# Inputs by feature, constant products in ten waits, interleaved rounding, one unit of gate columns and adjacent halves in a two-block transformer kernel

### What does this kernel compute?

```python
# first block
h = x @ w_in[l]                                   # 2048 x 13080
... # four mixers: sparse attention, gated recurrence, pooling, spatial gating
mem_n = layer_norm(mem, mem_ln_g, mem_ln_b)
x = layer_norm(DEEPNORM_ALPHA * x + mixed, ...)
xa = cross_attention(x, mem_n, ...)
x = layer_norm(DEEPNORM_ALPHA * x + xa, ...)
ff = conv_ffn(x, ffn_in[l], ffn_conv_w[l], ffn_conv_b[l], ffn_out[l])
x = layer_norm(DEEPNORM_ALPHA * x + ff, ...)
# sparse attention compresses keys and values with small weights
tb = t[:, blk] + pos[None, None, :, None, :]      # pos is nsa_cmp_pos (2, 32, 64)
jnp.einsum('bclgd,lde->bcge', tb, w)              # w is nsa_cmp_w (2, 32, 64, 64)
# second block
q_m, k_m, v_m, o_m, i_m, f_m, q_a, k_a, v_a = split_columns(x @ w_in[l], IN_SPLITS_2)  # i_m, f_m: 4 columns each
y = jnp.concatenate([mlstm_mixer(...), dilated_attention(...)], axis=-1) @ w_out[l]
x = layer_norm_2(DEEPNORM_ALPHA_2 * x + y, ln_g[l, 0], ln_b[l, 0])
y = memory_cross_attention(x, mem, xq[l], xk[l], xv[l], xo[l])   # mem is mem_2, not normalized
x = layer_norm_2(DEEPNORM_ALPHA_2 * x + y, ln_g[l, 1], ln_b[l, 1])
y = (jax.nn.silu(x @ w1) * (x @ w3)) @ w2
x = layer_norm_2(DEEPNORM_ALPHA_2 * x + y, ln_g[l, 2], ln_b[l, 2])
```

### Which lines change?

- `x` and the second memory are passed to the kernel a second time laid out by feature (128 x 16 x 256); they are loaded in that form and split straight from SBUF, with no transposes for them. `x_again`, used by the first residual, is still loaded from the original.
- `stay_warm(bank, n)` issues n matmuls of the identity with the 384-column table of constants into a bank that is free; it stands in the opening, before and in the softmax waits of both cross attentions and the recurrence, before the dilated products and before the turning of four norms.
- In the opening, VectorE's low halves of weights are placed between the statistics and between the normalizations of the first memory.
- The eight gate columns of the second block come as one unit of 128 partitions x (16 x 8) columns in place of four units of 8 columns each; the later unit counts fall by 3.
- The compression weights and positions are passed in the order in which they are stored in SBUF.
- `act_hl` changes from [P, 2, DC, T] to [P, DC, 2, T], so the high and low halves of a chunk are adjacent.

```diff
...
           ("mix_out", 16), ("xq", 4), ("xo", 4), ("ffn_in", 8 * FB), ("ffn_out", 4 * FB),
-          ("gates2", 4), ("mlstm", 16), ("mlstm1", 16), ("dilated", 24), ("out2", 16), ("x2", 48), ("xo2", 16),
+          ("gates2", 1), ("mlstm", 16), ("mlstm1", 16), ("dilated", 24), ("out2", 16), ("x2", 48), ("xo2", 16),
           ("ffn2_in", 8 * FB), ("ffn2_out", 4 * FB)]
...
 KV1_BLOCK = [("F", 0, P, 0, 0), ("F", P, P, 0, T), ("F", 2 * P, SPARSE_GATES, 0, 2 * T)]
-GATE_BLOCK = [("F", 0, GATE_COLS, 0, 0)]
-def columns_of(unit):
+def part_of(unit):
     if BASE["nsa_kv"] + CB <= unit < BASE["xmem"]:
-        return KV1_COLS
-    return GATE_COLS if BASE["gates2"] <= unit < BASE["mlstm"] else UNIT
+        return slice(0, CB), slice(0, KV1_COLS)
+    if unit == BASE["gates2"]:
+        return slice(0, 1), slice(0, DC * GATE_COLS)
+    return slice(0, CB), slice(0, UNIT)
...
         A0 = W0 + 96 * KB
-        act_hl = place("act_hl", A0, [P, 2, DC, T], F32R)
-        act_h, act_l = act_hl[:, 0, :, :], act_hl[:, 1, :, :]
+        act_hl = place("act_hl", A0, [P, DC, 2, T], F32R)
+        act_h, act_l = act_hl[:, :, 0, :], act_hl[:, :, 1, :]
         x_again = place("x_again", A0 + 16 * KB, [P, NB, NT, UNIT])
...
-        mtok2 = place("mtok2", Y1, [P, NB, NT, UNIT])
+        mem2 = place("mem2", Y1, [P, DC, T])
         mtok = place("mtok", X0 + 16 * KB, [P, NB, NT, UNIT])
...
-            def load(src, cols=UNIT):
+            def load(src, cols=UNIT, chunks=CB):
...
                     sp.wait_ge(lo_done, g - SLOTS)
-                sp.dma_start(wraw[:, slot, :, 0:cols], src).then_inc(loaded[slot], 16)
+                sp.dma_start(wraw[:, slot, 0:chunks, 0:cols], src).then_inc(loaded[slot], 16)
...
-            tokens(tok, a["x"][0], tokens_in, (0, 1))
+            def features(dst, src, landed, which=range(NB)):
+                for q in which:
+                    sp.dma_start(dst[:, CB * q:CB * q + CB, :], src[:, CB * q:CB * q + CB, :]).then_inc(landed[q], 16)
+            features(res, a["x_features"], tokens_in, (0, 1))
             load(rows(win, 0, C_Q))
-            tokens(tok, a["x"][0], tokens_in, (2,))
+            features(res, a["x_features"], tokens_in, (2,))
             load(rows(win, UNIT, C_Q))
-            tokens(tok, a["x"][0], tokens_in, (3,))
+            features(res, a["x_features"], tokens_in, (3,))
             load(rows(win, 2 * UNIT, C_Q))
...
             ffn(a["ffn_in"][0], 0, a["ffn_in"][0], FF, a["ffn_out"][0])
-            column(win2, C2_GATE, GATE_COLS)
+            load(a["gates_2"], DC * GATE_COLS, 1)
             for g in range(2):
...
             sp.wait_ge(piece_ready, pieces("mixed2"))
-            tokens(mtok2, a["mem_2"][0], tokens_in)
+            features(mem2, a["mem_2_features"], tokens_in)
             column(a["w_out_2"][0], 3 * UNIT)
...
                         act.wait_ge(unit_done, g - SLOTS)
-                    c = columns_of(w.n["unit"] - 1)
-                    act.activation(whi[:, slot, :, 0:c], wraw[:, slot, :, 0:c], ACT.Copy).then_inc(hi_done, 1)
+                    k, c = part_of(w.n["unit"] - 1)
+                    act.activation(whi[:, slot, k, c], wraw[:, slot, k, c], ACT.Copy).then_inc(hi_done, 1)
...
+            def high_of(dst, src, q, landed):
+                act.wait_ge(tokens_in[q], landed)
+                c = slice(CB * q, CB * q + CB)
+                act.activation(dst[:, c, :], src[:, c, :], ACT.Copy).then_inc(high_ready, 1)
...
             act.dma_start(core[:, :], tab("core")).then_inc(core_in, 16)
-            high(act_h, 0, side(0))
-            high(act_h, 1, side(1))
+            high_of(act_h, res, 0, 16)
+            high_of(act_h, res, 1, 16)
             hi_by_pairs(2)
-            high(act_h, 2, side(2))
+            high_of(act_h, res, 2, 16)
             hi_by_pairs(1)
-            high(act_h, 3, side(3))
+            high_of(act_h, res, 3, 16)
             hi_by_pairs(1)
+            act.wait_ge(piece_ready, pieces("x"))
             gains_for("memory")
...
             for g in range(2):
-                small(n_w[64 * g:64 * g + 64], a["nsa_cmp_w"][0].rearrange("v l d e -> d v l e"))
-                with nc.allow_non_contiguous_dma("small"):
-                    small(n_pos[64 * g:64 * g + 64], a["nsa_cmp_pos"][0].rearrange("v l d -> d v l"))
+                small(n_w[64 * g:64 * g + 64], a["cmp_w_rows"])
+                small(n_pos[64 * g:64 * g + 64], a["cmp_pos_rows"])
             hi(5)
...
             small(l_tab[:, :], tab("causal"))
-            hi(8)
+            hi(5)
             mapping((l_e[:, :, :], l_e[:, :, :], ACT.Exp))
...
             for q in range(NB):
-                high(act_h, q, side(q))
+                high_of(act_h, mem2, q, 32)
                 hi(1 if q else 0)
...
                                 o = ps[:, bank + at:bank + at + 2 * T]
-                                pe.matmul(o, whi[:, slot, k, c:c + P], hi[:, :, kc, :], start=first, stop=False,
+                                pe.matmul(o, whi[:, slot, k, c:c + P], hi[:, kc, :, :], start=first, stop=False,
                                           skip_group_check=True)
-                                ins = pe.matmul(o[:, 0:T], wlo[:, slot, k, c:c + P], hi[:, 0, kc, :], start=False, stop=stop,
+                                ins = pe.matmul(o[:, 0:T], wlo[:, slot, k, c:c + P], hi[:, kc, 0, :], start=False, stop=stop,
                                                 skip_group_check=True)
...
+            def gate_columns():
+                b = w.at("block")
+                pe.wait_ge(block_saved, b - 2)
+                bank = ((w.n["block"] - 1) % 2) * 1024
+                pe.wait_ge(lo_done, w.at("unit"))
+                slot = (w.n["unit"] - 1) % SLOTS
+                for kc in range(DC):
+                    if kc % CB == 0:
+                        q = kc // CB
+                        if q in (1, 2):
+                            flip("x3", q + 1)
+                        pe.wait_ge(piece_ready, pieces("x3", q + 1))
+                    for n, (wt, op) in enumerate(((whi, act_h), (whi, act_l), (wlo, act_h))):
+                        ins = mm(ps[0:GATE_COLS, bank:bank + T], wt[:, slot, 0, kc * GATE_COLS:(kc + 1) * GATE_COLS],
+                                 op[:, kc, :], kc + n == 0, kc == DC - 1 and n == 2)
+                ins.then_inc(unit_done, 1)
...
-                src = {"memory": mtok, "mem2": mtok2}.get(name, tok)
-                if name == "x":
-                    pe.wait_ge(tokens_in[q], 16)
-                elif name == "mem2":
-                    pe.wait_ge(tokens_in[q], 32)
-                else:
-                    pe.wait_ge(normed, w.at("normed", NT))
+                src = mtok if name == "memory" else tok
+                pe.wait_ge(normed, w.at("normed", NT))
                 if bank is None:
...
+            def stay_warm(bank, n):
+                for _ in range(n):
+                    mm(ps[:, bank:bank + 3 * P], ident, core[:, :], True, True)
...
             pe.wait_ge(core_in, 16)
-            column(first_of="x", turning=("x", EARLY))
+            stay_warm(1024, 4)
+            column(first_of="x")
             column()
...
             square(alt_h, alt_l, "mixed", ("mixed", ((), (3,), (), ())))
+            stay_warm(PC, 9)
             column(first_of="x1", turning=("x1", EARLY))
...
                 x.then_inc(result_ready, 1)
+                stay_warm(0, 8 - qt)
                 pe.wait_ge(left_ready, w.at("left"))
...
                 column(T_BLOCK, units=1, hi=alt_h, lo=alt_l)
+            stay_warm(PC, 9)
             ffn("x2")
...
             make_bias(0, 0)
+            pe.wait_ge(sums_read, 3)
+            stay_warm(PC, 4)
             for q in range(2):
...
             pe.wait_ge(bias_saved, 1)
-            column(GATE_BLOCK, first_of="x3", turning=("x3", ((), (2,), (3,), ())))
+            gate_columns()
             column()
...
                 make_bias(1 + g, PT_)
+                stay_warm(PC, 6 if g else 3)
                 pe.wait_ge(left_ready, w.at("left"))
...
                         assert w.n["block"] % 2 == qt
+                        if qt == 0:
+                            stay_warm(PT_, 9)
                         column(T_BLOCK, units=3, hi=alt_h, lo=alt_l, first_of="mixed2", last=False)
...
             column(T_BLOCK, hi=alt_h, lo=alt_l)
-            column(T_BLOCK, hi=alt_h, lo=alt_l, turning=("mem2", EARLY))
+            column(T_BLOCK, hi=alt_h, lo=alt_l)
...
                     column()
+                else:
+                    stay_warm(PO, 7)
                 pe.wait_ge(left_ready, w.at("left"))
...
             square(act_h, act_l, "xb")
+            stay_warm(PC, 9)
             ffn("x5")
...
                     dve.wait_ge(hi_done, g)
-                    c = columns_of(w.n["rounded"] - 1)
-                    dve.tensor_tensor(wlo[:, slot, :, 0:c], wraw[:, slot, :, 0:c], whi[:, slot, :, 0:c].bitcast(F32),
```

(66 more changed lines are left out.)

### What does the profiler show before the change?

How to read it: one execution, slowest core, us unless ns; L and a number is a source line. 1 busy time by engine, 2 the same in 40 slices (tenths; PEclk the granted TensorE clock), 3 DMA queues, 4 the chain that set the end, 5 groups by cost and what they waited for, 6 DMA issues and landing times.

```text
span 3481.1 us, 43177 instructions
## 1 busy us (share of the span) xinstructions
PE 3307.9 (95%) x18449; PEld 2866.9 (82%) x18449; DVE 2009.5 (58%) x1571; ACT 1350.1 (39%) x890; POOL 0.2 (0%) x4
## 2 busy tenths in 40 slices
PE   7899999999969999999989989899999999999997
PEld 7888788887758888888879888689987788888886
DVE  5445566757566666665565675664445554444555
ACT  3323455533324444443333442343333444444332
POOL 0000000000000000000000000000000000000000
PEclk9999999999989999999999999999999999999999
DMA  7734455668435555555645445465445455555553
GB/s 246 197 134 145 166 196 195 237 240 293 161 109 178 183 182 183 191 196 193 217 167 172 162 141 178 159 210 169 161 167 173 159 178 191 192 181 187 191 193 129
DMA packets 328480, 635.59 MB, mean 183 GB/s; under 512 B 29176, under 2 KB 34980, under 8 KB 326308
## 3 DMA queue, kind: packets, MB, share of 16 engines
q1 hardware_dynamic: 299008, 587.50, 50.0%
q10 hardware_dynamic: 29348, 46.25, 3.9%
HBM read 618.51 MB, written 15.20 MB: 182 GB/s over the span
## 4 chain that ended last, share of the span: by engine, by line
PE 87%; DVE 7%; ACT 2%; issue 1%; ACTq 1%; DMA 1%; DVEq 0%
PE ps L913 41%; PE ps L898 19%; PE ps L908 12%; PE ps L900 10%; PE ps L946 3%; PE ps L950 2%; DVE wlo L1291 1%; ACT whi L551 1%; ACTq L563 1%; DVE l_a L1344 1%; DVE tok L1456 1%; DVE tok L1461 1%; DVE l_b L1344 0%; DVE m_t L1344 0%; DVE bst L1430 0%
## 5 line engine op out<-in xcount | busy, mean ns | idle before, releaser
L1291 DVE TENSOR_TENSOR wlo<-wraw,whi 128x2048 fp32r<-128x2048 f32 x552 | 1244.6, 2267 | 858.5 <-ACT whi L551 849.7
L551 ACT ACTIVATE whi<-wraw 128x2048 fp32r<-128x2048 f32 x552 | 1039.9, 1896 | 1491.7 <-PE ps L913 679.5
L898 PE MATMUL ps<-act_hl,whi 128*128 128x512 f32 x2816 | 997.8, 399 | 0.0
L900 PE MATMUL ps<-act_hl,wlo 128*128 128x256 f32 x2816 | 791.7, 281 | 0.0
L913 PE MATMUL ps<-whi,act_hl 128*128 128x512 f32 x2176 | 678.6, 393 | 8.3 <-DVE wlo L1291 8.3
L898 PEld LDWEIGHTS ps<-act_hl,whi 128*128 128x128 f32 x2816 | 530.3, 188 | 132.4 <-DVE act_hl L1344 0.4
L900 PEld LDWEIGHTS ps<-act_hl,wlo 128*128 128x128 f32 x2816 | 533.2, 189 | 0.0
L913 PEld LDWEIGHTS ps<-whi,act_hl 128*128 128x128 f32 x2176 | 408.4, 189 | 94.8 <-DVE wlo L1291 5.8
L908 PE MATMUL ps<-act_hl,whi 128*128 128x256 f32 (+1 forms) x2432 | 450.3, 287 | 28.1 <-DVE wlo L1291 21.8
L913 PE MATMUL ps<-wlo,act_hl 128*128 128x512 f32 x1088 | 425.3, 391 | 0.0
L908 PEld LDWEIGHTS ps<-act_hl,whi 128*128 128x128 f32 (+1 forms) x2432 | 381.6, 192 | 34.5 <-issue 19.1
(11 more groups left out here) (285 smaller groups left out, 2360.2 us busy)
## 6 DMA issues: line engine op xcount, KB each, us to landing
wraw<-in_w_in SPq DMA_DIRECT2D x156, 1024.0 KB, 5.3
wraw<-in_w SPq DMA_DIRECT2D x132, 1024.0 KB, 5.2
wraw<-in_ffn_in SPq DMA_DIRECT2D x88, 1024.0 KB, 5.0
wraw<-in_ffn_out SPq DMA_DIRECT2D x44, 1024.0 KB, 5.1
wraw<-in_w_branch SPq DMA_DIRECT2D x16, 1024.0 KB, 5.1
wraw<-in_w_mix_out SPq DMA_DIRECT2D x16, 1024.0 KB, 5.8
wraw<-in_w_out SPq DMA_DIRECT2D x16, 1024.0 KB, 6.6
wraw<-in_xk SPq DMA_DIRECT2D x16, 1024.0 KB, 5.1
```

The costliest lines, as they stand in the source:

```text
L551: act.activation(whi[:, slot, :, 0:c], wraw[:, slot, :, 0:c], ACT.Copy).then_inc(hi_done, 1)
L898: pe.matmul(o, whi[:, slot, k, c:c + P], hi[:, :, kc, :], start=first, stop=False, skip_group_check=True)
L900: ins = pe.matmul(o[:, 0:T], wlo[:, slot, k, c:c + P], hi[:, 0, kc, :], start=False, stop=stop, skip_group_check=True)
L1291: dve.tensor_tensor(wlo[:, slot, :, 0:c], wraw[:, slot, :, 0:c], whi[:, slot, :, 0:c].bitcast(F32), ALU.subtract).then_inc(lo_done, 1)
```

### How fast was the old version?

| | |
|---|---|
| median of 3 runs | 3470.36 us (3468.05 to 3478.5) |
| profiled execution's own time | 3482.88 us |
| its span in the profile | 3481.1 us |
| TensorE matmul (PE) busy | 3307.9 us, 95% |
| weight load (PEld) busy | 2866.9 us, 82% |
| VectorE (DVE) busy | 2009.5 us, 58% |
| ScalarE (ACT) busy | 1350.1 us, 39% |
| mean granted TensorE clock | 0.978 of full |
| DMA | 635.59 MB, 183 GB/s; 29176 packets under 512 B |

### Faster or slower?

New time over old: 0.989, so faster.

The changed kernel takes 3432.41 us (median of 4, 3431.76 to 3435.08) against 3472.86 us (3468.05 to 3478.5): a ratio of 0.989, 95% interval 0.9876 to 0.9904. That is 40 us less, inside the range that was given and 7 us above the forecast. The profiled execution took 3435.08 us, its span is 3433.3 us.

What follows compares the result with a forecast made beforehand. TensorE, busy 95% of the span, and its waits were taken as the bound; terms summed to 51 us, taken as 45 because savings partly return as longer waits, giving 3425 us, range 3400 to 3448.

Steps and rivals of the forecast that it cites:

- Opening: From the start through the first memory's statistics and small transfers: direct features, interleaved rounding and contiguous sources save 16.7 us.
- Interleaving low halves of weights with the memory's statistics: Opening, 33 to 60 us: low halves of weights wait behind the memory's statistics; interleaving gives about 4 us.
- The contiguous small transfers: Opening, ScalarE's queue: contiguous sources give back 6 us of TensorE's wait and 2.5 us of the slow block behind.
- The features in their final layout: Opening: features loaded directly take about 2.4 us out before the first product, and 1.8 us of sixteen later transposes.
- Clock: In TensorE's waits: constants multiplied there hold the clock up, 2.2 us in the opening and 18 us at nine others.
- about 2 us at each of nine: Nine waits outside the opening: constants holding the clock up save about 2 us at each, 18 us.
- Second block: Second block: 32 transposes of the second memory go, 3.5 us, and the wait behind four gate units, 4.2 us.
- That wait: Second block: four gate units hold all four slots, so the next weight is rounded only after them; 4.2 us.
- The transposes of the second memory: Second block: 32 transposes of the second memory go, saving 3.5 us.
- Adjacent halves: Products of 512 and 256 columns: split read may cost 5 ns more, times 2816 13 us, counted half, 6 us.
- The rival: Constants at low clock or late outlast the waits and delay ready operands; ends near 3485 us; slower given 0.02.

### Why was the prediction right, and where its sum was wrong?

The time was forecast at 3425 us (3400 to 3448) and measured at 3432.41; a gain of 45 us was expected and 40 came. The mechanism was named: a change pays where TensorE's work or a wait of it on the chain goes. The main cause of the outcome is that TensorE's waits in the opening went, for weights that had been rounded late; the forecast had put 16.7 us there and a little more, 20, on the clock. The pieces of the first block's first norm are turned (transposed on TensorE) at 923.67 us, where two traces of the kernel before have them at 938.47 and 939.96 us, so 14.8 to 16.3 us are gained by then; with the old order of rounding alone put back 4.4 us of it were lost, with the scattered small transfers alone put back 6.7. The second block gave 10.7 to 12.8 us more and the constant products, over the whole kernel, about 9. That the total came so near is in part luck: the term for the adjacent halves gave nothing, the one for the clock less than half, the second block more than forecast, and up to 18 us of the difference between the two executions traced first came with a pace of TensorE that changes between executions of one kernel.

- **Opening, forecast 16.7 us and 2.2 more from the clock; 14.8 to 16.3 us came in all.** Interleaving low halves of weights with the memory's statistics was put at 4 us; with that alone undone the kernel took 3436.84 us, 4.4 more. The contiguous small transfers were put at 8.5 us; with that alone undone it took 3439.14 us, 6.7 more by the medians and 3.5 by the traces; ScalarE's queue is busy with their issue for 19 us in the kernel before and rounds no weights meanwhile. The features in their final layout were put at 2.4 us at the first product and gave 0.5 (14.73 to 14.23 us): once the transposes were gone ScalarE had its activations at 8.05 us and waited for the weights' transfer until 9.69 us. The step that failed was to take the transposes' chain as the only thing ahead of the first product. What the features gave beyond that was not run alone.

ScalarE in the first microseconds of the kernel after, from its timeline:

```profile
6.99 1.06 ACT L597 ACTIVATE act_hl<-res 128x1024 fp32r<-128x1024 f32 x1 [0.23 <-DMA res<-laid_x_features]
9.69 2.00 ACT L564 ACTIVATE whi<-wraw 128x1024 fp32r<-128x1024 f32 x2 [1.65 <-DMA wraw<-in_w_in]
```

- **Clock, forecast 20 us; about 9 us came.** Without the constants the two lowest executions took 3440.74 and 3441.90 us, 8.3 and 9.5 above the changed kernel. By the traces, with 9 us taken off for the slower pace in one network, the constants are worth an estimated 6 us against the changed kernel's traced execution (span 3448.7 against 3433.3 us) and 12 us against that of the kernel with the halves 16 KB apart (3428.0 us). The step that failed is "about 2 us at each of nine": the nine waits were priced alike, and they are not.

Ahead of a norm's first product the price was nearly right, where the clock held. Ahead of the first cross attention and of the two feed-forward networks the eight transposes took 1.97 us in all nine cases of the three traces without constants, and 1.09 us in 12 of 15 cases of the five traces with them; two of the three others are in the changed kernel's own trace. Stretches of it ahead of the first cross attention (us, busy and count of PE, PEld, DVE, ACT, POOL, granted clock, DMA share, GB/s):

```profile
920.00:922.00 2.00, 0.94 (x9) 0.86 (x8) 2.00 (x4) 0.00 (x0) 0.00 (x0) 1.00 0.00 0
922.00:924.00 2.00, 0.51 (x4) 0.33 (x3) 2.00 (x4) 1.02 (x1) 0.00 (x0) 0.77 0.00 0
924.00:926.00 2.00, 2.00 (x11) 2.00 (x10) 2.00 (x4) 0.32 (x1) 0.00 (x0) 0.50 0.00 0
```

and of the changed kernel with the halves apart, one microsecond earlier:

```profile
919.00:921.00 2.00, 0.93 (x9) 0.85 (x8) 2.00 (x4) 0.00 (x0) 0.00 (x0) 1.00 0.00 0
921.00:923.00 2.00, 0.50 (x5) 0.30 (x4) 2.00 (x4) 1.02 (x1) 0.00 (x0) 1.00 0.00 0
923.00:925.00 2.00, 1.96 (x17) 1.72 (x16) 2.00 (x3) 1.03 (x1) 0.00 (x0) 1.00 0.00 0
```

A granted clock of 0.50 is the lower level, 1.2 GHz. In both traces TensorE did the same until then: 5.97 us of constants, about 1.1 us idle, eight transposes, 1.50 us idle. In one the clock fell, in the other it did not; why stays open. In the kernel before it was down from 934 to 944 us there. The eight transposes and the 48 products behind them took 8.90 us then, 8.16 where the clock fell late and 7.16 where it held.

In the second block's recurrence the constants cost time. Without them the clock falls while TensorE is idle and is back at full when 96 products begin; with them it falls later, and the products run into it. The same 96 products, in the chain of the changed kernel and then of the one without constants:

```profile
2011.75 13.25 PE ps L919 x96
```

```profile
2027.30 11.74 PE ps L919 x96
```

They took 13.21 to 13.25 us in all five traces with constants and 11.74 or 11.75 in all three without. A slow stretch costs only the TensorE work that lies in it and on the chain, so moving it can lose as well as gain.

In the opening the clock fell too: with constants until 11.04 us TensorE was at its full pace when the products began at 14.23, and the matmuls slowed from 15 to 18.6 us. The first 48 products took 7.31 us there, 8.05 in the trace with the halves apart, and 7.98 without constants, so the 2.2 us forecast here did not come. The granted clock of the rows is no guide in these first microseconds: without constants it reads 1.00 throughout, though three products take 0.64 us until 18.7 us and 0.36 us after. The Trainium skill, TensorE: Matmul & The Clock Gate, section "What's actually happening", says that the number of slow matmuls at a kernel's start differs from run to run of the same kernel; the two traces of the kernel before agree, with 7.99 and 7.43 us for the same first 48 products.

- **Second block, forecast 7.7 us beside the clock; 10.7 to 12.8 us came with it** (from the down loop, the last one, of the first feed-forward network to the turning of the norm ahead of the second network: 1183.3 and 1185.4 us in the two traces of the kernel before, 1172.6 in the changed kernel, and 1174.3 without the constants, so 9.0 to 11.1 without their share). Up to the third column of products there were 5.6 to 6.8 us, 0.6 of them from the constants: with one gate unit the next weights are rounded ahead, and 192 products run in 23.03 us at once, without the constants too, where before they began behind a wait and took 24.75 and 25.91 us. That wait had been put at 4.2 us. The transposes of the second memory that went gave 2.5 of 3.5 us forecast (over the first trace of the kernel before the lead grows from 34.0 to 36.5 us around them). Neither the gate unit nor this memory's layout was undone alone, and what gave the remaining 1.5 to 2.4 us beside the constants is open.

- **Adjacent halves, forecast 6 us (13 counted half); 0 came.** With the halves 16 KB apart again, and all else as changed, the kernel took 3432.41 us, the same median. The step that failed was to read 353 ns against 228 + 120 ns as the price of the split read. The products of a feed-forward network have two steady paces, 353 and 346 ns a pair for the same instructions; one network differs by about 9 us (502.1 us from turning to down loop in the first trace of the kernel before, 492.9 in the second). Both paces occur in the old code, in one execution (3474.63 us, first network 346, second 353), and in one execution of the changed code without constants.

So part of the measured gain is not work removed. In the two traced executions compared first, 3482.88 and 3435.08 us, the kernel before ran at 353 ns in both networks and the changed one at 346 in both; that is 18 of 48 us. The kernel before varies from 3464.86 to 3486.87 us, which such a pace in two networks would nearly cover, but only two of its executions were traced. With equal pace the change is worth an estimated 31 to 33 us: 30.8 from the spans of the second trace of before and of the changed kernel (3472.8 - 3433.3, less 8.7 us in the network that differs), and 32.5 from the lowest time of all executions of the kernel before (3464.86 us, not traced). The forecast without its term for the halves was 45 us by its sum; most of what is missing is the clock's.

What sets the pace is open. The eight traces hold sixteen networks. All eight that were entered with the clock at full (eight transposes of the first turning in 1.09 us) ran at 346 ns; of the eight entered at the lower clock (1.97 us) four ran at 353 and four at 346. That fits a pace fixed when the clock returns to full, and would make the constants worth more on average than their 9 us. But it is a count of few, and the kernel whose 512-column product reads two ranges 3 KB apart, which has the constants, took 10 us more in two of four executions that were not traced.

The rival, that the constants outlast the waits and hold up ready operands, can be dropped: in the changed kernel's trace they end 0.8 to 3.2 us before the next real work begins, and the idle rest of the waits fell from 28.4 to 12.6 us for the norms and from 19.2 to 5.0 for the softmax. What they cost, 1.5 us in the recurrence, came through the clock.

### What carries over to other kernels?

Before a gap of a few nanoseconds per instruction is credited to a layout, trace the same kernel twice: here a 2% slower pace of 1408 pairs came and went between executions of the same code, and undoing the layout cost nothing. Price a slow-clock stretch by the TensorE work inside it that is on the chain. Filling a wait can hold the clock, but it can also only postpone the fall, so look at what stands behind; whether filling the gaps between pieces as well would hold it every time was not tried. Look for small scattered transfers on the queue of an engine that also feeds the stream: here their issue held up the rounding of weights for 19 us.

### What did the runs show of the hardware that was not expected?

- The same loop of products (512 and 256 columns, float32 reduced, clock at 1.00) runs at 353 or 346 ns a pair for a whole network of 490 to 500 us, and changes between networks and between executions of one kernel. The down loop behind it, 1056 products of 512 columns, took 239.44 us behind the four networks at 353 ns and 239.40 or 239.41 behind the twelve at 346.
- After the same work of TensorE and the same idle gaps of about 1.1 and 1.50 us, the granted clock fell to 0.50 in one execution and stayed at 1.00 in another.
- Constants in a wait of the recurrence made the 96 products behind it slower, 13.2 us instead of 11.7, in every trace.
- Issuing one transfer of 16 KB in pieces of 4 bytes held ScalarE's queue for 10.85 us, 10.57 and 10.03 us in other runs; a second one of the same form shortly behind took 3.95 to 4.74 us. The same 16 KB in contiguous rows took 0.68 us.
- In the products of the feed-forward networks a moving operand in two ranges, 16 KB or 3 KB apart, cost TensorE nothing against 512 adjacent columns: all three ran at 346 ns a pair.
